# Products of constants in TensorE's waits of a two-layer trunk with 32 routed experts

**Profile.** The page is one execution under the profiler, slowest core; times in us unless marked ns, Lnnn a source line. Parts: engine busy times, 40 slices in busy tenths (PEclk is TensorE's granted clock), DMA queues, the critical chain, the costliest instruction groups (busy, mean ns, idle before and its releaser), DMA issues.

```text
span 893.2 us, 13503 instructions
## 1 busy us (share of the span) xinstructions
PE 828.3 (93%) x4686; PEld 465.3 (52%) x4686; DVE 317.3 (36%) x855; ACT 263.6 (30%) x616; POOL 58.7 (7%) x65
## 2 busy tenths in 40 slices
PE   4999989899999999997999988998999999999977
PEld 2445864565555555443444477555555555554443
DVE  1554841742222222222222558228322222322222
ACT  3212632322223222222310256123222232222231
POOL 0333000000000000000032310010000000000000
PEclk9999989899999999997999989898999999999979
DMA  9560000999999999999054400039899999999911
GB/s 335 218 216 18 13 1 3 405 352 419 417 418 418 418 418 417 417 414 353 0 195 147 142 12 1 1 122 420 346 417 417 418 418 417 417 418 417 405 67 48
DMA packets 55922, 243.81 MB, mean 273 GB/s; under 512 B 4048, under 2 KB 6736, under 8 KB 39248
## 3 DMA queue, kind: packets, MB, share of 16 engines
q1 hardware_dynamic: 55040, 242.35, 67.9%
q10 hardware_dynamic: 848, 1.03, 0.3%
HBM read 242.31 MB, written 1.05 MB: 272 GB/s over the span
## 4 chain that ended last, share of the span: by engine, by line
PE 73%; DVE 8%; SPq 6%; DMA 6%; issue 4%; ACT 2%; POOL 1%; ACTq 0%; DVEq 0%; POOLq 0%
PE PS L1787 19%; PE PS L1533 12%; PE PS L1819 10%; PE PS L1860 7%; PE PS L1699 6%; PE PS L1831 6%; PE PS L1505 6%; DMA ring<-in_w_up 5%; SPq L574 4%; PE PS L1755 2%; SPq L578 2%; PE PS L1541 1%; PE PS L1548 1%; PE PS L1632 1%; SPq L521 1%
## 5 line engine op out<-in xcount | busy, mean ns | idle before, releaser
L1787 PE MATMUL PS<-ring,aT 128*64 128x256 f32 x1984 | 225.5, 380 | 6.6 <-DMA ring<-in_w_up 6.6
L1787 PEld LDWEIGHTS PS<-ring,aT 128*64 128x64 f32 x1984 | 142.2, 137 | 107.1 <-issue 45.6
L1819 PE MATMUL PS<-ring,ocat 128*64 128x512 f32 x512 | 123.5, 604 | 0.0
L1533 PE MATMUL PS<-ring,aT 128*128 128x512 f32 (+1 forms) x256 | 109.4, 583 | 6.4 <-ACT aT L770 4.0
L1433 DVE TENSOR_TENSOR ocat<-ocat,PS 128x128 f32<-128x128 f32 x64 | 18.4, 288 | 209.6 <-ACT ocat L935 206.2
L1533 PEld LDWEIGHTS PS<-ring,aT 128*128 128x128 f32 x256 | 48.5, 193 | 64.4 <-issue 62.7
L1831 PE MATMUL PS<-pdt,tok 64*128 64x512 f32 x512 | 76.5, 417 | 5.8 <-DVE tok L1445 5.8
L931 ACT ACTIVATE ocat<-PS 128x256 f32<-128x256 f32 x64 | 24.6, 384 | 180.0 <-PE PS L1787 180.0
L925 ACT ACTIVATE pdt<-PS,aT 128x512 fp32r<-128x512 f32 x64 | 44.0, 688 | 110.2 <-PE PS L1819 104.4
L1860 PE MATMUL PS<-ring,aT 128*128 128x512 f32 x128 | 62.0, 645 | 2.6 <-issue 2.6
L1831 PEld LDWEIGHTS PS<-pdt,tok 64*128 64x128 f32 x512 | 43.4, 184 | 36.8 <-issue 23.1
(11 more groups left out here) (252 smaller groups left out, 781.8 us busy)
## 6 DMA issues: line engine op xcount, KB each, us to landing
ring<-in_w_gate SPq DMA_DIRECT2D x64, 1024.0 KB, 15.9
ring<-in_w_up SPq DMA_DIRECT2D x64, 1024.0 KB, 18.0
ring<-in_w_down SPq DMA_DIRECT2D x64, 1024.0 KB, 18.4
ring<-in_w_in SPq DMA_DIRECT2D x6, 2048.0 KB, 13.7
ring<-in_w_out SPq DMA_DIRECT2D x4, 2048.0 KB, 9.3
ring<-in_w_ple_gate SPq DMA_DIRECT2D x4, 2048.0 KB, 20.6
ring<-in_w_in SPq DMA_DIRECT2D x2, 1664.0 KB, 14.6
w_proj<-in_w_ple_proj SPq DMA_DIRECT2D x2, 1024.0 KB, 11.6
```

The source lines that it names most:

```text
L1533: ins = mm(PS[:, b, 0:n], aT[:, k, t * P:(t + 1) * P], w[:, k, :], start=(k == 0), stop=(k == KD - 1))
L1787: ins = mm(PS[half * BLK:(half + 1) * BLK, GU_BANK, 0:FF], xb, w[half][:, k, :], start=(k == 0), stop=(k == KD - 1))
L1819: ins = mm(PS[half * BLK:(half + 1) * BLK, bank_, :], hT[:, r % 2, k, :], w[:, k, half * CB:(half + 1) * CB], start=(k == 0), stop=(k == K ...
```

**Timings so far.**

- time, median of 3 (lowest, highest): 891.46 us (889.71, 892.19)
- profiled execution, its own time: 895.03 us
- its span in the profile: 893.2 us
- mean granted TensorE clock: 0.969
- PE busy: 828.3 us (93%)
- DVE, ACT busy: 317.3 us, 263.6 us
- HBM read: 242.31 MB

**Task.**

```python
for i in range(DEPTH):                       # DEPTH = 2, x is (1, 256, 1024) float32
    a = rms_norm(h, attn_norm[i])
    z = a @ w_in[i]                          # 1024 x 1952
    c_q, c_kv, k_rope, dq, dk, dv = jnp.split(z, offsets, axis=-1)
    o_mla = mla_group(...)                   # 8 heads
    o_diff = diff_group(...)                 # 4 heads, two softmax maps each
    h = h + jnp.concatenate([o_mla, o_diff], axis=-1) @ w_out[i]
    m = rms_norm(h, ffn_norm[i])
    h = h + hierarchical_moe(m, ...)         # top 1 of 4 groups, then top 2 of its 8 experts; w_gate, w_up: 1024 x 256
    gate = jax.nn.sigmoid(rms_norm(h, ple_norm[i]) @ w_ple_gate[i])
    h = h + gate * (p[i] @ w_ple_proj[i])
```

**Change tried.** A helper `spare` issues n products of two constants (`ones`, 128 x 128, and `iota_slot`, up to 512 columns, float32) into a PSUM bank from which the result is read by nobody. It is called at six places in each layer: once with 256 columns ahead of the first turned probabilities of the attention; once behind the attention's last product; twice ahead of the wait for the routing counts; twice behind the product that ranks the tokens, ahead of the dispatch; once behind the last combine of the expert loop; and once behind the first tile's transposes of the residual, ahead of the wait for their copies. No wait and no semaphore is added or taken away, and the loop itself is unchanged.

```diff
+            def spare(b, n=1, cols=CB):
+
+                for _ in range(n):
+                    mm(PS[:, b, 0:cols], ones, iota_slot[:, 0:cols], start=True, stop=True)
+
...
                     if m == 0:
                         pe.wait_ge(*s_hTv.at(l, 6))
                         pe.wait_ge(*s_hTs.at(l, 6))
+                        spare(0, 1, SEQ)
                     turn(m)
                     turn(m + 1)
...
                     values(m)
                     values(m + 1)
 
+                spare(7)
                 turn_tile(l, 1, ocat, 0)
                 turn_tile(l, 1, ocat, 1)
...
                 for j in range(1, 4):
                     proj_part(j)
+                spare(3, 2)
 
                 pe.wait_ge(*s_M.at(l))
                 mm(PS[:, 5, 0:4 * NE], ones, Mall[:, :, :].rearrange("p j n -> p (j n)"), start=True, stop=False)
                 mm(PS[:, 5, 0:2 * NE], tri, rt["M"][:, :, :].rearrange("p t n -> p (t n)"), start=False,
                    stop=True).then_inc(s_pos.sem, 1)
+                spare(3, 2)
...
                 combine(end, -2).then_inc(s_prev.sem, 1)
                 combine(end, -1, stop=True)
+                spare(GU_BANK)
+
...
                 turn_tile(l, 3, h, 0)
+                spare(GU_BANK)
                 aT_ready(l, 3, 0)
                 arrival(pe, ITEM[l, "gate0"])
                 gate_part(0, 0)
```

**Forecast.** TensorE, at half clock after idle, was taken to set the end behind loop and attention, the DMA stream the loop's end. 4.6 + 1.8 = 6.4 us, less 1 for a later clock return: 886.0 us, range 882.0 to 890.0.

**Outcome.** The edit saved 0.8% of the run time.

The changed kernel takes 884.10 us (median of 4, 883.10 to 885.14) against 891.83 us for the kernel before in the same runs (889.71 to 892.30): 7.7 us less, ratio 0.992, 95% interval 0.9902 to 0.9938. The profiled execution of the changed kernel took 883.28 us, with a span of 881.5 us and a mean granted clock of 0.992. That of before took 895.03 us, with a span of 893.2 us and a clock of 0.969. It is an unusually long one: 35 later executions of before lay between 886.4 and 893.8 us, at mean clocks of 0.971 to 0.980. The 11.7 us between the two spans are therefore more than the change is worth; the 7.7 us are the result.

What follows compares the result with a forecast made beforehand.

Steps and rivals of the forecast that it cites:

- 4.6 us behind the loop: Behind the expert loop, both layers: full clock returns sooner after the new products, 2.3 us per layer, 4.6 in all.
- 1.8 around the attention: Around the attention: 1.2 us per layer gained behind it, 0.3 per layer lost ahead of it, net 1.8 us for both layers.
- nothing at the dispatch: At the dispatch: some 3 us shorter but worth nothing, as DMA share is 1.01 from there to the loop's end.
- 2.3 us per layer: Behind the loop: 3.0 us of cold gate-product time go, minus a delay of 0.7, leaving 2.3 us per layer.
- 6.0 us of cold gate products: Behind the loop: cold gate-projection time of 6.0 us, of which 3.0 us go once full clock returns at about 416.
- the step of 1.2 us per layer: Behind the attention: new product fills most of 1.55 us idle before 16 transposes; clock back sooner gives about 1.2 us per layer.
- 0.3 us per layer: At the attention's start: the 256-column product ahead of its first turn costs 0.3 us per layer.
- the forecast's 3: At the dispatch: 8.29 us of work get some 3 us shorter.
- The forecast's strongest way to a slower kernel: Loop and attention: clock not back sooner; gate projection 1.2 us, turned output about 0.7 us later per layer; 896 us; slower 0.05.

**Why the prediction was right, and where it was wrong.**

The forecast was 886.0 us with a range of 882 to 890; the kernel took 884.1, 7.7 us less than before. The direction is right, and so is the mechanism behind the expert loop, but the sum was made of the wrong terms: 4.6 us behind the loop, 1.8 around the attention, nothing at the dispatch. That the time fell into the range is in part luck, as one term was too large and two were too small.

**The main cause.** The new products keep TensorE's clock at its higher level, 2.4 GHz, or bring it back sooner, through the short waits of four places, and the work behind each place runs faster. The mean granted clock was 0.971 to 0.980 in 35 executions of the kernel before and 0.990 to 0.992 in four of the changed one. Within one and the same kernel the time goes with it too: the eight slowest-clocked executions of before (0.971) have a median of 892.5 us, the two at 0.980 took 886.4 and 887.8. No single place carries the gain. With all products but those behind the expert loop the kernel took 886.2 us, with all but those at the dispatch 886.4, with all but those around the attention 887.0, against 884.1 with all. Each group is therefore worth 2 to 3 us once the others are there: 2.1, 2.3 and 2.9 from the medians, 2.8, 2.9 and 2.7 from the ratios to before, since the kernels were measured in two sets. The intervals of these ratios are 1.2 to 1.6 us to each side, so the ranking of the three is open, and so is whether they add up exactly. That the products act through the clock is clearest at the dispatch: a stretch at half clock is there in all ten layers that lack the products and in none of the eight that have them. The Trainium skill, "TensorE: Matmul & The Clock Gate", Part 1: The HAM clock gate, says that the clock depends on how busy the array has recently been and is 1.2 GHz when cold and 2.4 GHz when warm. The traces agree, with a granted clock of 0.50 or 1.00, and with gate products of 1.67 us (four in 6.67 us, nearly all at half clock) and 0.89 us (eight in 7.10 us).

**Behind the loop: mechanism right, size too large.** The forecast had one cold new product, a late start of the gate projection, full clock soon after, and 2.3 us per layer. With these products alone the clock fell during the first of them and was back 3.4 us later, as forecast; with all products it never fell there in the first layer. In these two traces the stretch behind the loop is 2.4 to 3.2 us shorter than in the trace of before. That trace is one draw: over all nine the stretch takes 12.1 to 14.0 us with the products and 12.4 to 15.4 without, a mean difference of 1.6 us in the first layer and 2.1 in the second. The time gained was 1.6 us with these products alone, and 2.1 us (2.8 by the ratios) by leaving them out, not 4.6. The forecast's 6.0 us of cold gate products are those of the trace of before, which had 10.2 us at half clock behind both loops; two other traces without these products had 3.4 and 6.8 behind the first.

**Behind the attention: the step of 1.2 us per layer failed in the first layer.** There TensorE waits 0.64 us for the turned data, and in the trace with all products the clock had already fallen over 2 us before TensorE reached the new product. The product took 2.0 us at half clock, the transposes started 0.9 us later, and the stretch up to the ranking product was 0.8 us longer. In two other traces with the product, in which the clock fell later, that stretch was 0.4 us shorter than before. In the second layer the wait was 1.5 us and the stretch got 1.0 us shorter, close to the forecast. The forecast used the wait of the second layer for both. With this product alone the kernel took 0.9993 of the time before (0.997 to 1.0015).

**At the attention's start: counted as a loss, was a gain in the traces.** The forecast priced the 256-column product at 0.3 us per layer. It cost nothing: the stretch from the attention's start to its last group of products takes 36.5 us in the first layer with and without it. And the forecast missed that TensorE waited 1.20 and 0.42 us there in the second layer, that the clock then fell, and that 6.8 us of the attention ran at half clock. Four traces without this product out of five show that stretch, none of the four with it does, and wherever it is missing the attention is 2.6 to 2.8 us shorter. What it is worth in the median is not settled: alone it gave 0.9989 (0.9973 to 1.0006).

**At the dispatch: counted as nothing, was worth 2 to 3 us.** The forecast held that the weight stream, with a DMA share of 1.01 through the loop, sets the loop's end whatever happens before. That share was read over 180 to 400 us, and hides a gap: at 192 to 196 us it was 0.52 and 0.62, because four regions were full and the next load waits until the second block has let go of one. That load is tied to the second block, the block to its tables, the tables to the dispatch; the chain of waits runs over TensorE's blocks for the first 160 us of the loop and only then over the loads. With the dispatch's products alone the second block started 19.4 us behind the ranking product instead of 20.8, the next load after 23.3 us instead of 24.7, and the loop was then as long as before. Over all nine traces it is 240.5 to 241.0 us from the ranking product to the last combine with these products and 241.1 to 243.1 without. The four products themselves cost nothing, as forecast. The dispatch got 2.0 us shorter, not the forecast's 3; 1.4 us of it arrive, as VectorE's work on the tables then sets the time. With everything but these four products the kernel took 886.4 us, 2.3 us more than with all (2.9 by the ratios).

**The other side.** The forecast's strongest way to a slower kernel was a clock that does not come back sooner, with the cold products delaying what follows, for 896 us. In the trace with all products it happened in one place out of eight, the end of the first attention, for 0.8 us.

**What to carry to other kernels.**

Where TensorE waits a microsecond or two and its work is heavy behind the wait, look for the granted clock in the stretch behind, not in the wait. Products of constants in the wait are nearly free if they end before the awaited data. If they don't, what follows starts later by the part that sticks out: 0.9 us for a product of 2.0 us in a wait of 0.6. A load queue's mean share near 1 over a loop does not say that the work ahead of the loop is free: look for the one dip at the loop's start, and who issues the load that ends it. Where executions of one kernel differ in their clock by chance of timing, price a part by leaving it out of the whole and by many executions, in one set with the whole, not by one trace against another.

**What the runs showed of the hardware.**

- The same kernel, with the same data, had between 35 and 52 us at half clock in 35 executions (an estimate from mean clocks of 0.980 and 0.971 over about 890 us) and times from 886.4 to 893.8 us. I had taken the stretches of the one trace as fixed.
- The parts move each other's stretches. With only the product behind the attention, the clock fell behind the first layer's loop for 3.4 us and not 10.2, although nothing was changed there, and single executions ran from 884.8 to 894.4 us.
- No long wait is needed for the clock to fall: at the start of the second attention it fell behind waits of 1.20 and 0.42 us with small transposes between them. A 256-column product there, 0.67 us in the trace, went with the loss of a stretch of 6.8 us at half clock.
